# A fused two-block transformer kernel: the first projections read a transposed copy of x, and the row roots are applied to their outputs

### What does this kernel compute?

```python
hn = rms_norm(h, mix_pre_g)                      # row root of x, gain per column
proj = hn @ w_in                                 # 1024 -> 512 q, 128 k, 128 v, 512 a, 512 gate
q, k, v, u = ...
attn_out = sliding_window_attention(q, k, v, attn_sinks, rel_bias)   # window 128, 8 heads, T5 bias
# conformer_conv: a * sigmoid(gate), depthwise conv of 31 taps, layer norm, silu, pointwise
conv_out = conformer_conv(u, conv_dw, conv_dw_b, conv_ln_g, conv_ln_b, w_conv_pw)
mixed = concatenate([attn_out, conv_out]) @ w_out
h = h + rms_norm(mixed, mix_post_g)
# then a gated feed-forward, and the second block (sparse attention, expert layer)
```

### Which lines change?

- The host lays out a second, transposed copy of x, which is loaded into y by chunks of 128 columns, two of the eight from ScalarE's queue. High and low halves of the activations are made from it directly, with the gain alone. Row scaling, the transposes at the start and the tiles by halves go away; the first tile waits for the chunks one by one.
- The inverse row roots are spread over the partitions by one product (ones by a diagonal matrix) and multiplied into gates, values and k on VectorE; for q they are in the scalar of the logits, for v in ScalarE's copy of the turned values.
- The bias rows come from one product with 8 rows of output, and a broadcast store replicates them.
- The order of the weight units is cg 0, ca 0, cg 1, ca 1, kk, v, q 0 to 3, cg 2, cg 3, ca 2, ca 3. The last two value tiles run between the first two score blocks and the rest of the attention.
- VectorE makes the low halves of all 14 of these units (before, 11 of them), spaced by five taps. The sequence of taps, exponentials, turned probabilities and last-chunk taps in the attention is another; a table load of ScalarE is issued inside it.

```diff
@@ -182,13 +182,22 @@
...
+        def mixing(name, first, c):
+            unit((name, c), KD, P, [(0, win[first + c])])
+
+        gates_at, values_at = QT + 2 + CC, QT + 2
+        for c in range(2):
+            mixing("cg", gates_at, c)
+            mixing("ca", values_at, c)
+        mixing("kk", QT, 0)
+        mixing("v", QT + 1, 0)
         for c in range(4):
-            unit(("q", c), KD, P, [(0, win[c])])
+            mixing("q", 0, c)
+        for name, first in (("cg", gates_at), ("ca", values_at)):
+            for c in range(2, CC):
+                mixing(name, first, c)
+        XT_BY_ACT = (0, 2)
...
+        diags_plan = [3, 3, 3, 3, 4, 8, 7]
         TAP_GROUPS = [(0, 8), (8, 16), (16, 24), (24, TAPS)]
-        brow = sc1[:, :, :, :].rearrange("p a h n -> p (a h n)")[:, 0:NH * SKEW].rearrange("p (h n) -> p h n", h=NH)
-        skew_dram = nc.dram_tensor("skew_rows", (P, NH, SKEW), F32).ap()
+        brow = sc1[:, :, :, :].rearrange("p a h n -> p (a h n)")[0:NH, 0:SKEW]
+        skew_dram = nc.dram_tensor("skew_rows", (NH, P, SKEW), F32).ap()
...
+        NORM_LOWS = [unit_at[key] + j for key in (("wg", 0), ("ci", 0), ("wq", 0)) for j in (1, 2)]
+        BESIDE_TAPS = range(unit_at[("ca", CC - 1)] + 1)
+        TAPS_PER_UNIT = 5
...
-                pe.wait_ge(s("relb_spread"), 1)
-                for h in range(NH):
-                    out = take("brow", h)
-                    full(pe.matmul(out[:, 0:SKEW], relbB[:, h, :], oneh[:, :], start=True, stop=True), "brow", h)
+                pe.wait_ge(s("relb_padded"), 1)
+                pe.wait_ge(s("relb_landed"), 32)
+                out = take("brow")
+                full(pe.matmul(out[0:NH, 0:SKEW], relb[:, :], oneh[:, :], start=True, stop=True), "brow")
+
+            def spread_roots():
+                pe.wait_ge(s("diag_made"), NT)
+                out = take("spread")
+                full(pe.matmul(out[:, :], ones[:, :], rt[:, :], start=True, stop=True), "spread")
 
             def first_projections():
-                by_halves(0, [(key, key) for key in (("cg", 0), ("ca", 0), ("cg", 1))])
+                tile(("cg", 0), ("cg", 0), ready=("x_split", 0))
+                tile(("ca", 0), ("ca", 0))
+                tile(("cg", 1), ("cg", 1))
+                spread_roots()
+                tile(("ca", 1), ("ca", 1))
                 bias_rows()
-                tile(("ca", 1), ("ca", 1))
-                for c in range(2, CC):
-                    tile(("cg", c), ("cg", c))
-                    tile(("ca", c), ("ca", c))
                 tile(("kk", 0), ("kk", 0))
                 tile(("v", 0), ("vT", 0))
                 for c in range(4):
@@ -608,6 +622,8 @@
                         for t in range(NT):
                             mm = pe.transpose(out[:, t * P:(t + 1) * P], vT[:, t * P:(t + 1) * P], ident[:, :])
                         full(mm, "v", 0)
+                for c in range(2, CC):
...
+                for c in range(2, CC):
+                    tile(("ca", c), ("ca", c))
                 for b in range(NT):
-                    last_chunk_taps(b)
+                    probs_turned(b)
                     if b + 2 < NT:
                         scores(b + 2)
-                    weighted_values(b)
+                        weighted_values(b)
+                        last_chunk_taps(b)
+                    else:
+                        last_chunk_taps(b)
+                        weighted_values(b)
...
-            for c in range(NT):
-                sp.dma_start(hN[:, c, :], A["x"][:, c, :]).then_inc(s(f"x_landed{c}"), 16)
-                if c == 1:
-                    sp.dma_start(vec[:, 0:NV], A["columns"]).then_inc(s("columns_landed"), 16)
-                    sp.dma_start(taps[:, 0:TAPS * CC], A["conv_dw"]).then_inc(s("columns_landed"), 16)
-                    stream(0)
+            stream(0)
+            for c in range(KD):
+                if c not in XT_BY_ACT:
+                    sp.dma_start(y[:, c, :], A["x_t"][:, c, :]).then_inc(s(f"xt_landed{c}"), 16)
+            stream(1)
+            for t in range(NT):
+                sp.dma_start(hN[:, t, :], A["x"][:, t, :]).then_inc(s(f"x_landed{t}"), 16)
+                if t == 1:
+                    stream(2)
+            sp.dma_start(taps[:, 0:TAPS * CC], A["conv_dw"]).then_inc(s("taps_landed"), 16)
             sp.dma_start(relb[0:BUCKETS, :], A["rel_bias"]).then_inc(s("relb_landed"), 16)
             sp.dma_start(oneh[:, :], onehot_rows).then_inc(s("relb_landed"), 16)
             sp.dma_start(sinkb[:, :], A["attn_sinks"].rearrange("(a h) -> a h", a=1).partition_broadcast(P)).then_inc(
                 s("sinks_landed"), 16)
 
-            for u in range(1, 6):
...
+            wait_read(sp, ("brow",))
+            sp.dma_start(skew_dram, brow.unsqueeze(1).to_broadcast([NH, P, SKEW])).then_inc(s("skew_out"), 16)
+            def bias_back():
+                sp.wait_ge(s("skew_out"), 16)
+                back = bass.AP(skew_dram.tensor, P - 1, [[SKEW - 1, P], [P * SKEW, NH], [1, 2 * P]])
+                sp.dma_start(biasT[:, :, :], back).then_inc(s("bias_landed"), 16)
...
+                if u == unit_at[("q", 2)]:
+                    bias_back()
...
+                act.dma_start(vec[:, 0:NV], A["columns"]).then_inc(s("columns_landed"), 16)
+                for c in XT_BY_ACT:
+                    act.dma_start(y[:, c, :], A["x_t"][:, c, :]).then_inc(s(f"xt_landed{c}"), 16)
                 act.wait_ge(s("ones_made"), 2)
                 root_table()
+                act.wait_ge(s("columns_landed"), 16)
+                for c in range(KD):
+                    act.wait_ge(s(f"xt_landed{c}"), 16)
+                    act.activation(XH[:, c, :], y[:, c, :], ACT.Copy, scale=vcol("mix_pre", c)).then_inc(s("xt_hi"), 1)
+                    if c == 0:
+                        cast_to(0)
+                cast_to(1)
                 norm_root(0, 0)
-                act.wait_ge(s("columns_landed"), 32)
                 norm_root(0, 1)
-                cast_to(0)
-                high_half(0, 0, "mix_pre")
-                cast_to(1)
+                cast_to(2)
                 norm_root(0, 2)
                 norm_root(0, 3)
-                cast_to(2)
-                high_half(0, 1, "mix_pre")
+
+            def spread_roots():
+                src = wait_full(act, ("spread",))
+                act.activation(rstd[:, :], src[:, :], ACT.Copy).then_inc(frees(("spread",)), 1)
 
             def bias_rows():
-                for h in range(NH):
-                    src = wait_full(act, ("brow", h))
-                    act.activation(brow[:, h, :], src[:, 0:SKEW], ACT.Copy).then_inc(frees(("brow", h)), 1)
+                src = wait_full(act, ("brow",))
+                act.activation(brow, src[0:NH, 0:SKEW], ACT.Copy).then_inc(frees(("brow",)), 1)
+
+            def sigmoid(c):
+                wait_read(act, ("cg", c))
...
+                cast_to(("ca", 0))
+                cast_to(("cg", 1))
+                spread_roots()
+                sigmoid(0)
+                cast_to(("ca", 1))
+                sigmoid(1)
+                bias_rows()
+                cast_to(("kk", 0))
+                act.wait_ge(s("taps_landed"), 16)
+                for key, dst in [(("vT", 0), vT[:, :])] + [(("q", c), q1[:, c, :]) for c in range(4)]:
+                    cast_to(("v", 0) if key == ("vT", 0) else key)
                     src = wait_full(act, key)
                     act.activation(dst, src[:, :], ACT.Copy).then_inc(frees(key), 1)
                     last_chunk_diags()
+                    if key == ("q", 0):
+                        src = wait_full(act, ("v", 0))
+                        for t in range(NT):
+                            last = act.activation(v1[:, t, :], src[:, t * P:(t + 1) * P], ACT.Copy,
+                                                  scale=h_rec[:, t:t + 1])
+                        last.then_inc(frees(("v", 0)), 1)
+                for c in range(2, CC):
+                    cast_to(("cg", c))
+                    sigmoid(c)
...
-                    last_chunk_diags()
+                    if b == NT - 1:
+                        root_table()
+                    if b < 2:
+                        cast_to(("ca", 2 + b))
+
+                exps(0)
+                for b in range(NT):
+                    if b + 1 < NT:
+                        exps(b + 1)
...
+                    if b < 2:
+                        last_chunk_diags()
...
-                dve.memset(relb[BUCKETS:BUCKETS + 1, :], NEG).then_inc(s("dve_link"), 1)
+                dve.memset(relb[BUCKETS:BUCKETS + 1, :], NEG).then_inc(s("relb_padded"), 1)
+                low(0, s("w_beside"))
+                dve.wait_ge(s("columns_landed"), 16)
+                for c in range(KD):
+                    dve.wait_ge(s("xt_hi"), c + 1)
+                    dve.scalar_tensor_tensor(out=XL[:, c, :], in0=y[:, c, :], scalar=vcol("mix_pre", c),
```

(212 more changed lines are left out.)

9 lines of the change are left out of this document (3 added, 6 removed).

### What did one profiled run look like?

How to read it: one execution, slowest core, us unless ns; L and a number is a source line. 1 busy time by engine, 2 the same in 40 slices (tenths; PEclk the granted TensorE clock), 3 DMA queues, 4 the chain that set the end, 5 groups by cost and what they waited for, 6 DMA issues and landing times.

```text
span 2155.3 us, 29125 instructions
## 1 busy us (share of the span) xinstructions
PE 2120.4 (98%) x10648; PEld 1837.7 (85%) x10648; DVE 1443.8 (67%) x2713; ACT 857.8 (40%) x1306; POOL 1036.8 (48%) x573
## 2 busy tenths in 40 slices
PE   8989999999999999999999999999999999999999
PEld 7757888888877877899999999999998888888887
DVE  5973411110054995369999777778858899999897
ACT  5354522231264454253334444454443333333332
POOL 1203244443423333425466888888863455444451
PEclk9999999999999999999999999999999999999999
DMA  5202344444442222334446899998989999999996
GB/s 179 88 20 68 99 118 127 117 118 116 117 115 77 80 75 71 118 109 117 117 143 202 257 275 322 280 313 261 266 294 329 385 377 388 373 377 371 359 393 230
DMA packets 240489, 444.14 MB, mean 206 GB/s; under 512 B 102459, under 2 KB 152028, under 8 KB 240220
## 3 DMA queue, kind: packets, MB, share of 16 engines
q1 hardware_dynamic: 152060, 299.07, 42.0%
q0 software_dynamic: 55488, 134.83, 19.2%
q10 hardware_dynamic: 32800, 8.39, 1.8%
HBM read 397.71 MB, written 44.50 MB: 205 GB/s over the span
## 4 chain that ended last, share of the span: by engine, by line
PE 68%; POOL 15%; DVE 7%; issue 4%; DMA 3%; ACT 2%; SPq 0%; DVEq 0%; ACTq 0%; POOLq 0%
PE bank L469 21%; PE bank L473 21%; PE bank L472 21%; POOL gate_matrices L1151 11%; POOL y L1160 4%; DMA gate_matrices<-scat_gate,scat_at 2%; DVE m L1979 1%; PE bank L923 1%; DVE xn L1980 1%; PE bank L645 1%; DMA wraw<-in_peer_v 1%; ACT sc L1302 1%; ACT WH L1191 0%; DMA y<-in_peer_u_rows,gidx 0%; DMA wraw<-in_peer_u 0%
## 5 line engine op out<-in xcount | busy, mean ns | idle before, releaser
L1140 POOL TENSOR_TENSOR WL<-wraw,WH 128x1024 fp32r<-128x1024 f32 x171 | 436.9, 2558 | 723.0 <-ACT WH L1191 723.0
L1191 ACT ACTIVATE WH<-wraw 128x1024 fp32r<-128x1024 f32 x411 | 434.9, 1060 | 628.8 <-PE bank L469 396.0
L469 PE MATMUL bank<-XH,WH 128*128 128x384 f32 (+2 forms) x1864 | 668.2, 358 | 6.2 <-DVE XL L1694 2.4
L473 PE MATMUL bank<-XH,WL 128*128 128x384 f32 (+2 forms) x1864 | 657.4, 353 | 0.0
L472 PE MATMUL bank<-XL,WH 128*128 128x384 f32 (+2 forms) x1864 | 656.9, 352 | 0.0
L469 PEld LDWEIGHTS bank<-XH,WH 128*128 128x128 f32 x1864 | 351.3, 188 | 38.9 <-issue 5.9
L472 PEld LDWEIGHTS bank<-XL,WH 128*128 128x128 f32 x1864 | 351.5, 189 | 28.9 <-issue 0.7
L473 PEld LDWEIGHTS bank<-XH,WL 128*128 128x128 f32 x1864 | 350.9, 188 | 28.6
L2297 DVE TENSOR_TENSOR WL<-wraw,WH 128x1024 fp32r<-128x1024 f32 x240 | 293.1, 1222 | 67.0 <-ACT WH L1191 66.5
L469 PE MATMUL bank<-WH,GH 128*128 128x512 f32 x768 | 298.9, 389 | 2.2 <-issue 1.7
L473 PE MATMUL bank<-WH,GL 128*128 128x512 f32 x768 | 298.8, 389 | 0.0
(11 more groups left out here) (313 smaller groups left out, 2565.7 us busy)
## 6 DMA issues: line engine op xcount, KB each, us to landing
wraw<-in_peer_u SPq DMA_DIRECT2D x128, 512.0 KB, 4.9
wraw<-in_peer_v SPq DMA_DIRECT2D x128, 512.0 KB, 7.2
activations<-ac SPq DMA_DIRECT2D x122, 192.0 KB, 3.8
ar<-activations SPq DMA_DIRECT2D x122, 192.0 KB, 4.7
gr<-gate_matrices SPq DMA_DIRECT2D x124, 128.0 KB, 6.1
wraw<-in_w_gate SPq DMA_DIRECT2D x22, 512.0 KB, 3.8
wraw<-in_w_up SPq DMA_DIRECT2D x22, 512.0 KB, 3.6
wraw<-in_w_down SPq DMA_DIRECT2D x22, 512.0 KB, 3.6
```

The lines of the kernel that those rows point to most:

```text
L469: mm = pe.matmul(out, wh, xh, start=first, stop=False)
L473: return pe.matmul(out, wl, xh, start=False, stop=last)
L1140: pool.tensor_tensor(WL[:, u % NW, 0:m], wraw[:, u % NR, 0:m], WH[:, u % NW, 0:m].bitcast(F32), ALU.subtract).then_inc(s("w_lo"), 1)
L1191: act.activation(WH[:, u % NW, 0:k * n], wraw[:, u % NR, 0:k * n], ACT.Copy).then_inc(s("w_hi"), 1)
```

### How fast was the old version?

| what | value |
|---|---|
| median of 3 runs | 2157.62 us (2157.29 to 2162.92) |
| the profiled execution | 2157.34 us, span 2155.3 us |
| TensorE busy | 2120.4 us (98%) |
| VectorE busy | 1443.8 us (67%) |
| ScalarE busy | 857.8 us (40%) |
| GpSimd busy | 1036.8 us (48%) |
| chain that ended last | PE 68%, POOL 15%, DVE 7%, issue 4%, DMA 3%, ACT 2% |

### What happened to the run time?

Change in run time: +1.2%.

The changed kernel takes 2183.18 us (median of 4 runs, 2181.52 to 2184.07) against 2157.45 us before (2154.77 to 2162.92): ratio 1.0118, 95% interval 1.01 to 1.0136. It is slower by 25.7 us, where 12 us of gain were forecast.

The account below looks back on a forecast made before the run. TensorE bounds the front until the last q tile, then VectorE and TensorE alternate up to the mean: 79 + 76 + 2 = 157 us instead of 168, 11 saved, table load perhaps 1; 2145.5 us, range 2138 to 2152.

Parts of the forecast that it names:

- nearly free: Front of the kernel: the smaller bias product, replacing products of 5.42 us, was counted as costing almost nothing.
- 3%: Whole kernel: the chance the prediction gave to the change being slower, 0.03.
- The strongest way to the other side: Doubled x load and fuller VectorE starve TensorE 1 us or more per unit, moved tiles delay exponentials: about 2160 us.
- The start: Front, projections up to tile ca 1: ca 1 begins at 27 us instead of 38.22, about 11 us earlier.
- The attention stretch: First block, up to the mean: begins near 79 us, with 76 us of VectorE work, instead of 100.50 to 168 us.
- The gain: End of the first block's front: mean at 157 us instead of 168, 11 us saved, plus perhaps 1 from the table load.

### Why was the prediction wrong?

**The main cause.** The change makes the kernel slower through one store. It has the bias rows on 8 neighbouring partitions and lets a transfer replicate them to 1.5 MB; that transfer takes 34 us at 48 GB/s, where the store from 128 partitions took 5.1 us. The first weight unit behind it in the queue landed 34.7 us after its issue, and TensorE stands still for 27.5 us, then runs 4 us of products at the lower of its two clocks, 1.2 GHz (granted clock 0.50), a loss of some 2 us. With the bias rows alone made as before the changed kernel took 2159.99 us in place of 2183.18; with this part alone in the kernel before, that took 2176.91 us in place of 2158.55. With a store of the same size from 128 partitions (the heads 1 to 7 getting head 0's bias) the changed kernel took 2151.76 us, and 2151.8 + 27.5 + 2 = 2181.3 us, within 2 us of the measured time.

**The step that failed.** The prediction counted the bias part as products only: 5.42 us of TensorE replaced by something "nearly free". It gave no time to the store that now does the replication, nor asked what stands behind it in the queue. The source went from 128 partitions to 8 at the same bytes, which the diff shows; the price of the new form stood in no row of the trace before, and the forecast should have carried it as a risk larger than 3%.

**Why the store is slow.** With the eight rows on partitions 0, 4, 8 to 28 it ran at about 200 GB/s, four times as fast, all else the same. The Trainium skill (SBUF — State Buffer, Door 1: The DMA port swizzle) has four neighbouring partitions share one port of some 27 GB/s; by that, as an estimate, partitions 0 to 7 reach two ports and 54 GB/s, and every fourth partition eight ports and some 218 GB/s. The traces agree: 48 and about 200 GB/s. The Trainium skill (DMA: Bandwidth & Descriptors, Rules for kernel authors) also says that an outermost dimension of fewer than 16 confines a transfer to at most as many engines; during the slow store the engines' mean share was 0.44, which agrees with at most eight of sixteen at work. From 128 partitions the same pieces went at some 370 GB/s. How much of that last factor is the partitions and how much the outer dimension, 128 in place of 8, no run separates.

**The strongest way to the other side** was put on the doubled load of x and VectorE starving TensorE at each unit, and on moved tiles that delay the exponentials. Neither happened: with the quick store TensorE waited for the weight units 0.2 us in all, and VectorE's wait for exponentials in the changed kernel fell from 12.3 to 1.0 us. It named 2160 us, with another cause and 23 us too little.

**The start came out near its number, partly by luck.** The first tile was to be done at 12 to 13 us, the next two to wait a few microseconds for their weights, and the tile ca 1 to begin at 27 us. The first tile was done only at 17.2 us, the next two waited for nothing, and ca 1 began at 28.39 us: two errors that nearly cancel. The 11 us that the prediction booked for it also compare unlike things, as the bias products ran ahead of ca 1 before and run behind it now.

**The attention stretch held.** It was to begin near 79 us and to hold 76 us of VectorE's work. With the quick store it began at 78.59 us, VectorE was busy for 75.5 us of it, and the mean started 77.6 us later, at 156.23 us. In the other kernels with the new order it was 77.7 us twice, 78.8 us, and 81.1 us with the store moved to the other queue, where the granted clock was 0.92 on average against 0.95 to 0.99. Ten taps left out there gave 7.5 us (2144.29 us in place of 2151.76), so VectorE does set its end. The match of 78.59 us is partly luck too: the kernel with ten taps less, the same up to there, began at 81.64 us, as its granted clock was 0.50 from 10 to 16 us and not 1.00.

**The gain was oversized.** The prediction set a start of the mean at 157 us against 168 us, which was its end in the kernel before; the start was 164.37 us. The earlier mean is therefore worth 8.1 us and not 11. And the mean itself grew from 3.7 to 6.5 us, as TensorE had waited 6.6 us for VectorE and came back at the lower clock, which leaves 5.3 us at its end. The traced executions differ by 6.0 us over their whole span, nearly what was gained by then, and the medians by 7.6 us (2151.76 against 2159.4), not 12; what makes up the rest of the 7.6 is not shown.

**Nearly all of this gain is one product in place of eight.** With the bias rows made as before and the rest of the change kept, the kernel took 2159.99 us against 2158.55 (ratio 1.0011, 0.9996 to 1.0026): the transposed x, the roots moved to the outputs and the new order of the units gained nothing that can be told from noise. From the start of the bias products to the first scores that kernel took 51.8 us, the one with a single product and the quick store 45.5 us. And with all eight heads' rows computed and the store at about 200 GB/s the kernel took 2158.09 us, level with the kernel before. So no run that computes every bias row showed a gain, and whether one product with a quick store would gain as much in the kernel before was not measured.

### What carries over to other kernels?

When a change moves replication from an engine into a transfer, price the transfer by the partitions it reads and not by its bytes alone, and look at what is queued behind it and who waits for its end. A transfer that isn't urgent turns urgent if the weights stand behind it in the same queue. Compare like with like in a chain of waits: the start of an event with its start, and a front with the same work done in both. And where a change has several parts, measure what each gives alone: here the part that lost the time was also the only one that showed a gain.

### What did the runs show of the hardware?

- Eight rows of 1.5 KB, each sent 128 times: 48 GB/s from partitions 0 to 7, about 200 GB/s from partitions 0, 4 to 28, some 370 GB/s for the same bytes and pieces from 128 partitions, each row sent eight times.
- The slow store held its own queue and not the other one: a weight unit issued behind it landed after 34.7 us, one issued within 0.1 us of it from another queue after 3.8 us.
- The granted clock was 0.50 (1.2 GHz) from 56 to 70 us, with no product running, and the products came 0.43 us apart for the first 4 us after the stall, against 0.23 us later. After 6.6 us without a product the eight products of the mean took 6.5 us; where TensorE did not wait they took 3.7 us.
- The same code can start at either clock: after waits of 3.4 and 3.3 us ahead of the first projection the granted clock was 1.00 from 10 to 16 us in one execution and 0.50 in another, and the first scores began at 78.59 and at 81.64 us.
